# Output projection and feed-forward in whole fp32 column pairs and quads, with weights as they arrive, in an eight-core decoder layer

### What is the reference?

```python
D_MODEL, D_FF = 2048, 5632
...
    mix = jnp.concatenate([out_a, out_b, out_c], axis=-1)
    x = x + jnp.einsum('btm,md->btd', mix, w_o)
    h2 = rmsnorm(x, norm2_g)
    f = jax.nn.silu(jnp.einsum('btd,df->btf', h2, w_ffn_gate)) * jnp.einsum('btd,df->btf', h2, w_ffn_up)
    x = x + jnp.einsum('btf,fd->btd', f, w_ffn_down)
...
    y_prompt = rmsnorm(xp, final_norm_g)
    y_sample = rmsnorm(xs, final_norm_g)
```

### What does the change do?

The weights of the output projection and of the feed-forward part are no longer split; TensorE multiplies them in fp32 as they arrive. For the 64 prompt rows two products form a pair: one writes rows 0 to 63 of the PSUM bank and the other rows 64 to 127, each with 512 columns (two slices of the output, or gate and up of the same slice). For the 8 decode rows four products form a quad, which writes at rows 0, 32, 64 and 96 of a bank. Pairs of two chunks are issued together and quads of two chunks together. The room of the split weights becomes raw slots, 18 in the ring, and a slot is free when its chunk has been multiplied. Gate and up chunks alternate on the queue. The gated values of a block are transposed during the next block's gate and up. Squares and norms work on the new layout, and small products with a 0/1 matrix add up the parts of a row.

The diff, cut to its core:

```diff
-RAW_O = (13, 5, 6, 10, 12, 7, 8, 4, 3, 13, 5, 6, 11, 10, 12, 7)
-RAW_FF = (8, 4, 3, 9, 5, 6, 11, 10, 12, 7)
+SPLIT_ORDER = (1, 2, 0)
+GATES, X0H, X0L, X1H, X1L, X2H, X2L, X3L, LATE, TAB, POOLM, VALUES = range(10, 22)
+FIRST_SLOTS = (GATES, X0H, X0L, TAB, POOLM, X1H, X1L, X2H, X2L, 3, 4, 5, 6, 7, 8, 9, X3L, VALUES)
+SLOT_RING = (X0H, X0L, TAB, LATE, POOLM, X1H, X1L, X2H, X2L, 3, 4, 5, 6, 7, 8, 9, X3L, VALUES)
 def raw_slot(i):
     if i < N_IN:
         return (i + 2) % 3
-    return RAW_O[i - N_IN] if i < N_FFN0 else RAW_FF[(i - N_FFN0) % len(RAW_FF)]
+    n = i - N_IN
+    return FIRST_SLOTS[n] if n < len(FIRST_SLOTS) else SLOT_RING[(n - len(FIRST_SLOTS)) % len(SLOT_RING)]
 def split_slot(i):
-    return (i + 2) % 3 if i < N_IN else (5, 4, 3)[(i - N_IN) % 3]
+    return (i + 2) % 3
 def before(slot_of, i):
-    return next((j for j in range(i - 1, max(i - 20, -1), -1) if slot_of(j) == slot_of(i)), None)
+    return next((j for j in range(i - 1, max(i - 25, -1), -1) if slot_of(j) == slot_of(i)), None)
 def uses(slot_of, i):
...
-        raw_ring = sb("w_raw", [P, 3 * SLOT_IN])
-        hi_ring = sb("w_hi", [P, 3 * SLOT_IN], F32R)
-        lo_ring = sb("w_lo", [P, 3 * SLOT_IN], F32R)
+        with ExitStack() as early:
+            raw_ring = early.enter_context(nc.sbuf_tensor("w_raw", [P, 3 * SLOT_IN], F32))
+            w_hi, w_lo = [None] * 3, [None] * 3
+            for i in SPLIT_ORDER:
+                w_hi[i] = early.enter_context(nc.sbuf_tensor(f"w_hi{i}", [P, SLOT_IN], F32R))
+                w_lo[i] = early.enter_context(nc.sbuf_tensor(f"w_lo{i}", [P, SLOT_IN], F32R))
+        w_late = sb("w_whole", [P, 9 * SLOT_IN])
         tab = sb("tab", [P, TABLE_W])
...
-        raw_a = sb("w_raw_high_place", [P, 2, 4 * TW])
-        hi_more = sb("w_hi_more", [P, 4 * TW], F32R)
+        raw_a = sb("w_raw_high_place", [P, 3, 4 * TW])
         late = sb("gla_late", [P, 4 * TW])
-        raw_b = sb("w_raw_low_place", [P, 2, 4 * TW])
-        lo_more = sb("w_lo_more", [P, 4 * TW], F32R)
-        fT = sb("gated_split", [P, 2, 2, 4, MINE], F32R)
-        junk = sb("squares_unused", [P, CV])
-        def slots(ring):
-            return [ring[:, SLOT_IN * i:SLOT_IN * i + SLOT_IN] for i in range(3)] + [ring[:, 2048 * i:2048 * i + 2048] for i in range(2)]
+        raw_b = sb("w_raw_low_place", [P, 4, 4 * TW])
         spent = TABLE["inv_count"][0]
         gates_at = 5 * (CK + RANK + CV)
-        raw = slots(raw_ring) + [r[:, i, 0:2048] for i in range(2) for r in (raw_a, raw_b)] + \
-            [late[:, 0:2048], tab[:, spent:spent + 2048], gen[:, 2048:4096], pool_mem[:, 0:2048], gen[:, gates_at:gates_at + 2048]]
-        w_hi = slots(hi_ring) + [hi_more]
-        w_lo = slots(lo_ring) + [lo_more]
+        raw = [raw_ring[:, SLOT_IN * i:SLOT_IN * i + SLOT_IN] for i in range(3)] + [w_late[:, 2048 * i:2048 * i + 2048] for i in range(7)] + \
+            [gen[:, gates_at:gates_at + 2048]] + [r[:, q, 0:2048] for q in range(3) for r in (raw_a, raw_b)] + \
+            [raw_b[:, 3, 0:2048], late[:, 0:2048], tab[:, spent:spent + 2048], pool_mem[:, 0:2048], gen[:, 2048:4096]]
...
-        def ffn_first(kind, j):
+        def ffn_chunk(kind, j, q):
             if kind == "down":
-                return N_IN + N_O + (12 * j + 16 if j < NJ - 1 else 12 * NJ - 4)
-            return N_IN + N_O + (12 * j - 4 if j else 0) + (4 if kind == "up" else 0)
-        FFN_OF = {}
-        for j in range(NJ):
-            for kind in ("gate", "up", "down"):
-                for q in range(4):
-                    FFN_OF[ffn_first(kind, j) + q] = (kind, j, q)
+                return N_FFN0 + (12 * j + 16 if j < NJ - 1 else 12 * NJ - 4) + q
+            return N_FFN0 + (12 * j - 4 if j else 0) + 2 * q + (kind == "up")
+        FFN_OF = {ffn_chunk(kind, j, q): (kind, j, q) for j in range(NJ) for kind in ("gate", "up", "down") for q in range(4)}
...
-            b = before(raw_slot, i)
-            if b is not None:
+            b, slot = before(raw_slot, i), raw_slot(i)
+            if b is not None and b < N_IN:
                 sp.wait_ge(wlo_done, split_done(b))
-                if b < N_IN and BLOCK_OF[b][0] in TILED:
+                if BLOCK_OF[b][0] in TILED:
                     sp.wait_ge(raw_used, raw_uses(b))
-            elif raw_slot(i) in (3, 4):
+            elif b is not None:
+                sp.wait_ge(w_used, b + 1)
+            elif slot in (3, 4, 5):
                 sp.wait_ge(raw_used, 4 * len(TILED))
-                sp.wait_ge(wlo_done, split_done(N_IN - 1 if raw_slot(i) == 3 else N_IN - 2))
-            elif raw_slot(i) in (5, 6, 7, 8):
-                sp.wait_ge(w_used, AT["rc1", 0 if raw_slot(i) < 7 else 1] + 1)
-            elif raw_slot(i) == 9:
+                sp.wait_ge(wlo_done, split_done(N_IN - 1))
+                if slot == 5:
+                    sp.wait_ge(w_used, N_IN - 2)
+            elif slot in (6, 7):
+                sp.wait_ge(w_used, N_IN - 1)
+            elif slot in (8, 9, X3L):
+                sp.wait_ge(w_used, N_IN)
+            elif slot in (X0H, X0L):
+                sp.wait_ge(w_used, AT["rc1", 0] + 1)
+            elif slot in (X1H, X1L):
+                sp.wait_ge(w_used, AT["rc1", 1] + 1)
+            elif slot in (X2H, X2L):
+                sp.wait_ge(w_used, AT["rc1", 2] + 1)
+            elif slot == LATE:
                 sp.wait_ge(st_out, 32)
                 sp.wait_ge(o_tr, 1)
-            elif raw_slot(i) == 10:
+            elif slot == TAB:
                 sp.wait_ge(pl_done, 2 * NPOOL)
-            elif raw_slot(i) == 11:
+            elif slot == VALUES:
                 sp.wait_ge(s_mm, 1)
-            elif raw_slot(i) == 13:
+            elif slot == GATES:
                 sp.wait_ge(z_mm, 5)
-            elif raw_slot(i) == 12:
+            elif slot == POOLM:
                 sp.wait_ge(pl_mm, 1)
                 sp.wait_ge(u_out, 16)
...
+        def row_pair(pe, i, b, src, first, last):
+            for s in range(2):
+                n = 2 * b + s
+                mm = pe.matmul(psum[OWN * s:OWN * s + OWN, b, :], src[:, 0:OWN], raw[raw_slot(i)][:, 512 * n:512 * n + 512],
+                               start=first, stop=last, skip_group_check=True)
+            return mm
+        def row_quads(pe, i, src, first, last):
+            for n in range(4):
+                mm = pe.matmul(psum[QUAD * n:QUAD * n + DEC, 2, :], src[:, OWN:MINE], raw[raw_slot(i)][:, 512 * n:512 * n + 512],
+                               start=first, stop=last, skip_group_check=True)
+            return mm
...
-            for i in (N_IN, N_IN - 3, N_IN - 2, N_IN + 1, N_IN + 2, N_IN - 1, *range(N_IN + 3, N_CHUNKS)):
+            for i in (N_IN, N_IN - 3, N_IN - 2, N_IN + 1, N_IN + 2, N_IN + 3, N_IN + 4, N_IN - 1, *range(N_IN + 5, N_CHUNKS)):
                 load(sp, i)
...
-            def o_chunk(k):
-                i = N_IN + k
-                pe.wait_ge(wlo_done, split_done(i))
-                s = split_slot(i)
-                for n in range(4):
-                    mm = three(pe, psum[0:MINE, n, :], mix_hi[:, k, :], mix_lo[:, k, :], w_hi[s][:, 512 * n:512 * n + 512],
-                               w_lo[s][:, 512 * n:512 * n + 512], k == 0, k == KT - 1)
-                    if k == KT - 1 and n < 3:
-                        mm.then_inc(o_bank, 1)
-                mm.then_inc(w_used, 1)
+            def o_chunks(*ks):
+                for k in ks:
+                    pe.wait_ge(*arrived(N_IN + k, 0))
+                    row_pair(pe, N_IN + k, 0, mix[:, k, :], k == 0, False)
+                    row_pair(pe, N_IN + k, 1, mix[:, k, :], k == 0, False)
+                for k in ks:
+                    row_quads(pe, N_IN + k, mix[:, k, :], k == 0, False).then_inc(w_used, 1)
+            def o_chunks_back(*ks):
+                last = ks[-1] == KT - 1
+                for k in ks:
+                    pe.wait_ge(*arrived(N_IN + k, 0))
+                    mm = row_quads(pe, N_IN + k, mix[:, k, :], False, k == KT - 1)
+                if last:
+                    mm.then_inc(o_bank, 1)
+                    for b in range(2):
+                        for k in ks:
+                            mm = row_pair(pe, N_IN + k, b, mix[:, k, :], False, k == KT - 1)
+                        if b == 0:
+                            mm.then_inc(o_bank, 1)
+                    mm.then_inc(w_used, len(ks))
+                else:
+                    for k in ks:
+                        row_pair(pe, N_IN + k, 0, mix[:, k, :], False, False)
+                        row_pair(pe, N_IN + k, 1, mix[:, k, :], False, False).then_inc(w_used, 1)
+            pe.wait_ge(vc_ev, 8)
+            pe.wait_ge(zeroed, 1)
+            o_chunks(0)
             pe.wait_ge(vc_ev, 10)
-            pe.wait_ge(own_ev, 3)
-            o_chunk(0)
             pe.wait_ge(dec_ev, 5)
             pe.wait_ge(kp_done, 4)
...
-            pe.wait_ge(pl_lo, 1)
-            for k in range(5, MIX_C - 2):
-                o_chunk(k)
```

(342 more changed lines are left out.)

184 lines of the change are left out of this document (83 added, 101 removed).

### Where does the old version spend its time?

One profiled execution on the slowest core, in us unless ns is written; L12 is line 12 of the kernel. 1 busy time (PEld: TensorE's weight loads), 2 busy tenths in 40 slices (PEclk: granted clock), 3 DMA queues, 4 the chain that ended last, 5 costly groups with the idle time before them and its releaser, 6 DMA issues.

```text
span 842.5 us, 10134 instructions; the slowest of 8 cores (834.3 to 842.5 us)
## 1 busy us (share of the span) xinstructions
PE 803.1 (95%) x4334; PEld 574.8 (68%) x4334; DVE 515.9 (61%) x367; ACT 453.3 (54%) x383; POOL 49.2 (6%) x83
## 2 busy tenths in 40 slices
PE   5999999999999999999999999999999999999996
PEld 5999988878799778776656666655555555555553
DVE  4773343423433216257788888877777777777786
ACT  5832234324334115464677767766666566656666
POOL 0020000011000108101020000000000000000001
PEclk9999999999999999999999999999999999999999
DMA  8854354555543536799999999999999999999992
GB/s 256 279 161 148 109 197 182 175 166 151 178 131 118 158 105 211 232 269 263 304 336 301 338 335 336 336 340 335 341 334 344 330 339 336 343 333 337 338 325 72
DMA packets 34827, 215.32 MB, mean 256 GB/s; under 512 B 4989, under 2 KB 5038, under 8 KB 15694
## 3 DMA queue, kind: packets, MB, share of 16 engines
q1 hardware_dynamic: 32126, 203.67, 73.1%
q0 software_dynamic: 2368, 10.46, 4.6%
q10 hardware_dynamic: 288, 0.55, 0.3%
HBM read 212.89 MB, written 1.78 MB: 255 GB/s over the span
## 4 chain that ended last, share of the span: by engine, by line
PE 54%; DMA 33%; DVE 5%; ACT 4%; POOL 2%; issue 1%; SPq 0%; DVEq 0%; ACTq 0%; POOLq 0%
PE psum L575 14%; PE psum L577 13%; PE psum L576 13%; DMA gla_late<-in_w_down 12%; DMA gla_late<-in_w_up 10%; DMA gla_late<-in_w_gate 6%; PE psum L634 4%; DMA w_raw<-in_w 4%; DVE w_lo L552 3%; ACT w_hi L547 2%; PE psum L596 2%; PE psum L825 1%; DVE w_lo_more L552 1%; PE psum L1083 1%; POOL pooling_memory L728 1%
## 5 line engine op out<-in xcount | busy, mean ns | idle before, releaser
L552 DVE TENSOR_TENSOR w_lo<-w_raw,w_hi 128x1536 fp32r<-128x1536 f32 (+4 forms) x76 | 137.9, 1821 | 152.9 <-ACT w_hi L547 152.8
L547 ACT ACTIVATE w_hi<-w_raw 128x1536 fp32r<-128x1536 f32 (+4 forms) x76 | 115.9, 1533 | 149.6 <-PE psum L577 67.7
L575 PE MATMUL psum<-w_hi,inputs_split 128*128 128x384 f32 (+4 forms) x432 | 149.6, 346 | 0.3 <-ACT general L1226 0.3
L576 PE MATMUL psum<-w_hi,inputs_split 128*128 128x384 f32 (+4 forms) x432 | 144.4, 334 | 0.0
L577 PE MATMUL psum<-w_lo,inputs_split 128*128 128x384 f32 (+4 forms) x432 | 144.3, 334 | 0.0
L575 PE MATMUL psum<-w_hi,mix_split 128*72 128x512 f32 x264 | 106.5, 403 | 6.3 <-DVE w_lo L552 4.2
L577 PE MATMUL psum<-w_lo,mix_split 128*72 128x512 f32 x264 | 104.4, 395 | 0.0
L576 PE MATMUL psum<-w_hi,mix_split 128*72 128x512 f32 x264 | 104.2, 395 | 0.0
L575 PEld LDWEIGHTS psum<-w_hi,inputs_split 128*128 128x128 f32 (+2 forms) x432 | 77.1, 179 | 21.2 <-issue 19.2
L576 PEld LDWEIGHTS psum<-w_hi,inputs_split 128*128 128x128 f32 (+2 forms) x432 | 77.3, 179 | 2.3 <-issue 0.2
L577 PEld LDWEIGHTS psum<-w_lo,inputs_split 128*128 128x128 f32 (+2 forms) x432 | 77.2, 179 | 2.2
(11 more groups left out here) (251 smaller groups left out, 1179.7 us busy)
## 6 DMA issues: line engine op xcount, KB each, us to landing
w_raw<-in_w SPq DMA_DIRECT2D x47, 768.0 KB, 6.1
w_raw<-in_w_gate SPq DMA_DIRECT2D x10, 1024.0 KB, 18.7
w_raw_low_place<-in_w_gate SPq DMA_DIRECT2D x9, 1024.0 KB, 25.1
w_raw_high_place<-in_w_up SPq DMA_DIRECT2D x9, 1024.0 KB, 25.5
w_raw_low_place<-in_w_up SPq DMA_DIRECT2D x9, 1024.0 KB, 26.9
w_raw_high_place<-in_w_down SPq DMA_DIRECT2D x9, 1024.0 KB, 26.9
w_raw_low_place<-in_w_down SPq DMA_DIRECT2D x9, 1024.0 KB, 26.7
w_raw_high_place<-in_w_gate SPq DMA_DIRECT2D x8, 1024.0 KB, 26.6
```

What stands on the lines that cost most here:

```text
L547: act.activation(w_hi[split_slot(i)][:, x], raw[raw_slot(i)][:, x], ACT.Copy).then_inc(whi_done, 1)
L552: dve.tensor_tensor(w_lo[split_slot(i)][:, x], raw[raw_slot(i)][:, x], w_hi[split_slot(i)][:, x].bitcast(F32), ALU.subtract).then_inc(wlo_ ...
L575: pe.matmul(out, a_hi_, b_hi_, start=first, stop=False, skip_group_check=True)
L576: pe.matmul(out, a_lo_, b_hi_, start=False, stop=False, skip_group_check=True)
```

### How long did it take before?

| what | value |
|---|---|
| time before, median of 2 runs | 858.63 us (844.18 to 873.07) |
| profiled execution, its own time | 844.3 us |
| profiled execution, span of the slowest core | 842.5 us (cores: 834.3 to 842.5) |
| TensorE busy | 803.1 us (95%) |
| VectorE busy | 515.9 us (61%) |
| ScalarE busy | 453.3 us (54%) |
| bytes moved, rate over the span | 215.32 MB, 256 GB/s |
| chain that ended last | TensorE 54%, DMA 33%, VectorE 5%, ScalarE 4% |

### What happened to the run time?

The edit hardly moved the run time (+0.47%).

The changed kernel takes 1.0047 times the time of the kernel before, 95% interval 1.0025 to 1.0068: half a per cent slower, about 4 us. The forecast was 833 us, 11 us faster. The profiled execution took 848.5 us, its slowest core 846.7 us (before: 844.3 and 842.5 us). Some executions of either kernel were disturbed by a lower clock on one die and are left out of the ratio.

A forecast was written before the change was run, and what follows sets the result against it. The prediction took the weight stream, not TensorE, to bound the kernel from the output projection on: 844 us, less 5 for holes at the stream's start and 6 at the end, gives 833 us, range 819 to 858 us.

The forecast's parts named there:

- The stream remains the limit at 3.10 us a chunk: From the output projection on, weight loads at 3.10 us per 1.049 MB chunk still set the pace, TensorE staying just under.
- A chunk will take TensorE 2.75 to 3.0 us: TensorE's fp32 products for one weight chunk, two pairs and one group of quads, take 2.75 to 3.0 us, transposes included.
- the feared 3.35 us a chunk: Rival: pairs overlap less well than quads, TensorE becomes the limit, end near 890 us; slower by over 2% had chance 0.15.
- Splits off the path are worth nothing: The vanishing weight splits, 4.2 us a chunk on two engines, lie off the path, but for the last.
- Free slots fill the holes at the stream's start, 5 us: More free slots fill holes in the weight stream before it saturates, winning about 5 us.
- The one hole that was named, from 340 to 350 us: The stretch of the weight stream before saturation where the kernel before had a DMA share of 0.51.
- At the end an estimated 6 of 19 us go: Of 19 us from the last bytes (about 823.5 us) to the span's end (842.5 us), an estimated 6 go.

### Why was the prediction wrong?

The main cause: the feed-forward part is paced by its weight stream, which the change hardly shortens, and behind the landing of the last gate and up chunks the changed kernel has 34.9 us of work on TensorE's path where the kernel before had 29.8 (core 6, the slowest of both profiles). With 71 us of TensorE's products left out of feed-forward blocks 1 to 8 the kernel took 1.0047 times the time before, exactly what it takes with them; with 6 us left out behind that landing it took 0.9983 times.

- *The stream remains the limit at 3.10 us a chunk*: right. The DMA engines' share is 1.00 from 400 to 820 us in both kernels, at 337 GB/s before and 335 after from 480 to 780 us. The Trainium skill (DMA: Bandwidth & Descriptors, Specifications) puts the HBM limit of one core at about 358 GB/s; these two rates and the 342 GB/s without the 71 us of products agree, lying 4 to 6% under it.
- *A chunk will take TensorE 2.75 to 3.0 us*: right in kind, a little high. A pair group takes 3.58 / 4 = 0.90 us and a quad group 3.55 / 4 = 0.89 us, so a chunk of two pair groups and one quad group takes 2.68 us, against 2.77 before. Pairs overlap as well as quads do, so the feared 3.35 us a chunk, with which TensorE would have been the limit, did not come at full clock.
- *Splits off the path are worth nothing*: right. VectorE and ScalarE shed 585 us of busy time together, to no effect.
- *Free slots fill the holes at the stream's start, 5 us*: wrong in size. On core 6 the last up chunk landed at 803.92 us against 804.65, 0.7 us. The one hole that was named, from 340 to 350 us, did close, but as many bytes were missing from 320 to 340 and from 380 to 400 us, and 320 to 400 us as a whole moved 257 GB/s against 256. Part of this is that the core came to its first load of the output projection 4 us late (325.95 for 322.00 us); from there to the landing it took 4.7 us less than before, but as a mean of the eight cores only 2.3 us less (476.6 for 478.9). From 380 to 400 us it was not slots that were short: the engines were busy all the time, a third of it with 0.40 MB of GpSimd's transfers. And what the new slots are worth lies elsewhere. With 14 slots in place of 18 the kernel took 1.0158 times the time before; 0.6 MB were missing from 320 to 400 us but 2.5 MB from 400 to 480 us, where the stream's share fell to 0.88 to 0.94. The step overlooked that a slot is now held until its chunk is multiplied, no longer until it is split: the kernel before had a share of 0.99 to 1.00 there with ten or eleven raw slots. That most of the new slots pay for the longer hold fits these numbers, but no run changed the hold alone.
- *At the end an estimated 6 of 19 us go*: wrong, and the larger miss. The 19 us were those from the last bytes to the end; they became 24, from about 822.8 to 846.7 us. The splits gave back 4.4 us, as thought. But the estimate did not follow what the new order of work puts behind the last gate and up chunks. Grouping holds back the pairs of the third chunks until the fourth have landed, 3.5 us more behind the landing (with these pairs issued before it the kernel took 1.0011 times the time before: 3 us less). Gate and up chunks alternate and are multiplied together, so 5.4 us of products of both fourth chunks stand there, where 2.8 us of one chunk stood. ScalarE copies the turned values of the block before only behind the SiLU of the present one, so TensorE waits 1.9 us, and on this core and one other then runs its first pairs below full clock (with the copy put first the kernel took 1.0012 times the time before: 3 us less).

In sum, for core 6, 844 - 5 - 6 = 833 us became 844 - 1 + 5 = 848 us, the profiled execution's time. As means of the eight cores, the stream gave 2.3 us from its first load to that landing and the end took 3.9 us more; the other 1.9 us are a later start of the stream, and whether that belongs to the change is open. The two edits, the copy first and the pairs let go, were not tried together, so that they add up to a kernel faster than before is not shown.

### What carries over to other kernels?

When a stream of loads sets the pace, count only what lies behind the last landing that everything waits for. Grouping instructions over chunks to save switches moves work from ahead of that landing to behind it: keep the groups in the middle and take them apart in the last block. When a slot is freed by a later consumer than before, work out how many more slots the longer hold takes before crediting any to a deeper queue. Look also at whose packets fill the DMA engines: a share of 1.00 with a low rate is not a lack of slots. And ask in which order a helper engine takes two jobs when only one of them feeds the critical engine.
